# A mixture-of-experts block: gate and up weights asked for in two halves

**Trace summary.** How to read it: one execution, slowest core, us unless ns; L and a number is a source line. 1 busy time by engine, 2 the same in 40 slices (tenths; PEclk the granted TensorE clock), 3 DMA queues, 4 the chain that set the end, 5 groups by cost and what they waited for, 6 DMA issues and landing times.

```text
span 2096.0 us, 22625 instructions
## 1 busy us (share of the span) xinstructions
PE 1700.7 (81%) x7898; PEld 816.9 (39%) x7898; DVE 510.7 (24%) x1144; ACT 449.9 (21%) x880; POOL 214.6 (10%) x366
## 2 busy tenths in 40 slices
PE   5999877889989888888786499768887777878783
PEld 2444453446633333333233265444632332323331
DVE  1001355547411110111001701365610100001014
ACT  2311234534111111111111411334211111111111
POOL 0000300000011111111111000200011111111110
PEclk8999878989999999999999699869998999989897
DMA  9212453845299899999987412103689999999963
GB/s 347 78 40 81 172 190 135 312 167 211 80 407 417 351 417 418 384 417 405 417 360 270 162 42 94 67 0 124 249 348 416 414 404 409 403 405 375 412 266 141
DMA packets 144217, 566.28 MB, mean 270 GB/s; under 512 B 25178, under 2 KB 25892, under 8 KB 108708
## 3 DMA queue, kind: packets, MB, share of 16 engines
q1 hardware_dynamic: 121684, 524.61, 63.4%
q0 software_dynamic: 22464, 40.94, 5.2%
q10 hardware_dynamic: 16, 0.00, 0.0%
HBM read 614.72 MB, written 41.99 MB: 313 GB/s over the span
## 4 chain that ended last, share of the span: by engine, by line
PE 52%; DMA 30%; DVE 8%; ACT 4%; issue 3%; SPq 3%; POOL 0%; DVEq 0%; POOLq 0%; ACTq 0%
DMA wreg<-in_w_exp_up 25%; PE bank L855 18%; PE bank L424 8%; PE bank L430 7%; PE bank L716 4%; PE bank L876 4%; DMA wreg<-in_w_mod 3%; SPq L1004 2%; PE bank L400 2%; DVE areg L1866 1%; PE bank L745 1%; PE bank L843 1%; DMA vreg<-in_w_mod 1%; PE bank L409 1%; PE bank L753 1%
## 5 line engine op out<-in xcount | busy, mean ns | idle before, releaser
L855 PE MATMUL bank<-wreg,hreg 128*64 128x512 f32 x1152 | 291.8, 664 | 92.1 <-DMA wreg<-in_w_exp_up 89.5
L855 PE MATMUL bank<-qkreg,hreg 128*64 128x512 f32 x576 | 269.8, 624 | 46.4 <-issue 46.4
L855 PE MATMUL bank<-vreg,hreg 128*64 128x512 f32 x576 | 270.4, 625 | 0.0
L855 PEld LDWEIGHTS bank<-wreg,hreg 128*64 128x64 f32 x1152 | 95.1, 153 | 285.6 <-issue 285.6
L1821 DVE TENSOR_TENSOR tmp<-tmp,bank 128x256 f32<-128x256 f32 x72 | 30.3, 421 | 696.2 <-ACT tmp L1353 696.2
L1353 ACT ACTIVATE tmp<-bank 128x256 f32<-128x256 f32 x72 | 27.7, 385 | 650.2 <-PE bank L855 650.2
L855 PEld LDWEIGHTS bank<-qkreg,hreg 128*64 128x64 f32 x576 | 80.6, 144 | 215.3 <-issue 214.1
L424 PE MATMUL bank<-hreg,wreg 128*128 128x512 f32 (+2 forms) x416 | 159.8, 543 | 0.0
L430 PE MATMUL bank<-wreg,hreg 128*128 128x512 f32 (+1 forms) x384 | 158.5, 573 | 0.8 <-ACT hreg L1094 0.8
L876 PE MATMUL bank<-wreg,tmp 128*64 128x512 f32 x576 | 131.5, 597 | 24.0 <-issue 22.7
L876 PE MATMUL bank<-qkreg,tmp 128*64 128x512 f32 x288 | 130.3, 595 | 24.3 <-issue 24.3
(11 more groups left out here) (271 smaller groups left out, 1786.5 us busy)
## 6 DMA issues: line engine op xcount, KB each, us to landing
wreg<-in_w_exp_gate SPq DMA_DIRECT2D x72, 1024.0 KB
wreg<-in_w_exp_up SPq DMA_DIRECT2D x72, 1024.0 KB
wreg<-in_w_exp_down SPq DMA_DIRECT2D x72, 1024.0 KB
wreg<-in_w_mod SPq DMA_DIRECT2D x22, 2048.0 KB, 9.8
qkreg<-in_w_exp_gate SPq DMA_DIRECT2D x36, 1024.0 KB
qkreg<-in_w_exp_up SPq DMA_DIRECT2D x36, 1024.0 KB
qkreg<-in_w_exp_down SPq DMA_DIRECT2D x36, 1024.0 KB
vreg<-in_w_exp_gate SPq DMA_DIRECT2D x36, 1024.0 KB
```

Of the source, the lines that this page charges most:

```text
L855: last = mm(bank[2 + h][i * SLOTS:(i + 1) * SLOTS, :].rearrange("p (a n) -> p a n", a=2), xT[:, k, i * SLOTS:(i + 1) * SLOTS], w[i][:, :, ...
```

**Timings so far.**

| | us |
|---|---|
| median of 3 runs | 2099.92 |
| lowest and highest | 2085.35, 2104.05 |
| the profiled execution | 2097.83 |
| its span in the trace | 2096.0 |
| TensorE busy | 1700.7 (81%) |
| bytes moved | 566.28 MB, mean 270 GB/s |

**Reference program.**

```python
N_EXPERTS = 64; TOP_K = 6; D_MODEL = 1024; D_EXPERT = 256

def block_ffn(args):
    b, e = args
    rows = lax.dynamic_slice(row_tok, (b * MOE_BLOCK,), (MOE_BLOCK,))
    xb = t_pad[rows]
    hb = jax.nn.silu(xb @ w_eg[e]) * (xb @ w_eu[e])
    return hb @ w_ed[e]
...
routed = jax.ops.segment_sum(y * row_w[:, None].astype(y.dtype), row_tok,
                             num_segments=n_tok + 1)[:n_tok]
return shared + routed
```

**Modification.** The gate and up load of an expert is cut in two along k, in the middle of each partition's run: k 0 to 3 and k 4 to 7, for gate and up each. TensorE signals after the fourth k of `gate_up`, and SyncE then asks for the first halves; the second halves are asked for where the whole was. `gate_up` still waits for everything of its two experts. Some semaphores of other stages are shared between the layers with running counts.

```diff
 def gate_up(q, h, g):
     for i in range(2):
-        pe.wait_ge(sem(f"gate_up_loaded{l}_{2 * h + i}"), (g + 1) * 32)
+        pe.wait_ge(sem(f"gate_up_loaded{l}_{2 * h + i}"), (g + 1) * 64)
 ...
             last = mm(...)
+        if k == KO // 2 - 1:
+            last.then_inc(sem(f"gate_up_half{l}"), 1)
     last.then_inc(sem(f"gate_up{l}"), 1)
 ...
-def gates(e, j, cond=None):
-    for at, w in ((0, w_exp_gate), (2048, w_exp_up)):
-        sp.dma_start(slot[j][:, at:at + 2048], w[l, bass.ds(e, 1)].rearrange("o (p k) n -> p (o k n)", k=KO), cond=cond)\
-            .then_inc(sem(f"gate_up_loaded{l}_{j}"), 16)
+def gates(e, j, cond=None, halves=(0, 1)):
+    for half in halves:
+        for at, w in ((0, w_exp_gate), (2048, w_exp_up)):
+            sp.dma_start(slot[j][:, at + half * 1024:at + (half + 1) * 1024],
+                         w[l, bass.ds(e, 1)].rearrange("o (p k) n -> p (o k n)", k=KO)
+                         [:, half * 1024:(half + 1) * 1024], cond=cond)\
+                .then_inc(sem(f"gate_up_loaded{l}_{j}"), 16)
 ...
+        sp.wait_ge(sem(f"gate_up_half{l}"), g * 2 + h - 1)
+        for i in range(2):
+            gates(e[i] % SKIP, 2 * h + i, e[i] < SKIP, (0,))
         sp.wait_ge(sem(f"gate_up{l}"), g * 2 + h - 1)
         for i in range(2):
-            gates(e[i] % SKIP, 2 * h + i, e[i] < SKIP)
+            gates(e[i] % SKIP, 2 * h + i, e[i] < SKIP, (1,))
 ...
-act.wait_ge(sem(f"ret_dist{l}"), 1)
+act.wait_ge(sem("ret_dist"), l + 1)
```

More of the change, by code:

```diff
@@ L1143, in _ @@
                 chain(A(lnz, lnz, ACT.Exp, scale=-1.0))
-                A(lnz, lnz, ACT.Ln, bias=1.0).then_inc(sem(f"lnz{l}"), 1)
+                A(lnz, lnz, ACT.Ln, bias=1.0).then_inc(sem("lnz"), 1)
                 for t in range(TILES):
@@ L1208, in _ @@
                     if h >= 1:
-                        act.wait_ge(sem(f"ret_D{l}"), h)
+                        act.wait_ge(sem("ret_D"), 4 * l + h)
                     lgf, lgb, nlb, c256f, c256b = (retc[:, (l * 5 + a) * 4 + h:(l * 5 + a) * 4 + h + 1] for a in range(5))
@@ L1214, in _ @@
                     A(E4[:, 2, :], dist, ACT.Exp, scale=lgf, bias=c256f)
-                    A(E4[:, 3, :], dist, ACT.Exp, scale=nlb, bias=c256b).then_inc(sem(f"ret_E{l}"), 1)
+                    A(E4[:, 3, :], dist, ACT.Exp, scale=nlb, bias=c256b).then_inc(sem("ret_E"), 1)
                 read_outT(0)
@@ L1490, in _ @@
                     key = ("z", l, t)
-                    dve.wait_ge(sem(f"lnz{l}"), 1)
+                    dve.wait_ge(sem("lnz"), l + 1)
                     b = product(dve, key)
@@ L1550, in _ @@
                 TS(tmp[:, 0:512], dist, 0.0, None, ALU.max)
-                TS(tmp[:, 512:1024], dist, -1.0, 0.0, ALU.mult, ALU.max).then_inc(sem(f"ret_dist{l}"), 1)
+                TS(tmp[:, 512:1024], dist, -1.0, 0.0, ALU.mult, ALU.max).then_inc(sem("ret_dist"), 1)
                 D4 = tmp[:, 1024:2048].rearrange("p (a n q) -> p a n q", a=2, n=2)
@@ L1554, in _ @@
                 for h in range(4):
-                    dve.wait_ge(sem(f"ret_E{l}"), h + 1)
+                    dve.wait_ge(sem("ret_E"), 4 * l + h + 1)
                     if h:
@@ L1563, in _ @@
                     link(TT(D4[:, :, 1, :], E4[:, 0], E4[:, 1], ALU.add))
-                    dve.sem_inc(sem(f"ret_D{l}"), 1)
+                    dve.sem_inc(sem("ret_D"), 1)
                     if h == 0:
```

**Predicted.** The prediction took the DMA engines to bound the routed experts. It set 20 us lost to smaller packets against 15 to 20 us won by early asking, +2 us, and forecast 2102 us, range 2082 to 2128 us.

**After the run.** Change in run time: +0.54%.

| | before | after |
|---|---|---|
| median of 20 runs, us | 2096.83 | 2107.11 |
| lowest and highest | 2085.35, 2105.28 | 2101.20, 2120.76 |
| ratio after / before | | 1.0054, 95% interval 1.0039 to 1.0069 |
| span of the profiled execution | 2096.0 | 2099.4 |
| DMA packets of the kernel | 144217 | 181081 |

What follows compares the result with a forecast made beforehand.

Steps and rivals of the forecast that it cites:

- 20 us lost: Routed experts: smaller gate and up packets cost 23 us over some 144 experts, perhaps 20 us where DMA binds.
- 15 to 20 us won: Places where the DMA queue runs dry: 7 us at the two loop starts, 8 to 13 us at four more.
- no change above 1%: Whole kernel: time within 1% of before, chance 0.60, against 0.14 for faster and 0.26 for slower.
- the DMA engines bind in the expert loops: Routed experts, 1600 to 1650 us: DMA share 1.02 at 416 GB/s, so the DMA engines bind.
- an earlier request there brings nothing in earlier: Routed experts: two experts' transfers queue behind others, so asking half a product earlier leaves order and bytes unchanged.
- each packet costs about 10 ns whatever its size: Gate and up packets, 8 KB to 4 KB: fixed cost taken as 10 ns each, 0.16 us an expert.
- The line through two stretches of the trace before: Boot, 83 ns a packet at 1.87 KB, and experts, 216 ns at 5.54 KB: about 14 ns fixed cost.
- the boot's tiny packets: Boot stretch: its tiny packets inflate the 14 ns fixed cost a packet, so 10 was taken.
- The count of 144 experts: Expert loops: 72 transfers into two of the four slots, some 144 experts, 23 us of packet cost.
- asking early gives back 3.5 us at the start of each loop: Loop starts, layers 0 and 1: first half asked for at the middle of the 7.09 us product, 7 us together.
- The added issues on SyncE hide behind the queue: SyncE, gate and up requests: the extra issues hide behind the DMA queue; no time was charged for them.
- The strongest way named to the faster side: Whole kernel: packets have no fixed cost and all dry time comes back, 2080 us; faster by over 1%, chance 0.14.

Runs made afterwards that it cites:

- quarters: Kernel before with gate and up cut in quarters of 2 KB runs, nine transfers an expert, all asked for after the whole gate_up: 1.0314, 2162.98 us.

**Why the prediction was right in its range and missed a term.**

The prediction was 2102 us, 2082 to 2128, with a net of +2 us out of 20 us lost and 15 to 20 us won, and no change above 1% as the likeliest case. The measured time is 2107.11 us, +10 us. The main cause of the slower time is the packets: gate and up weights go in 4 KB pieces instead of 8 KB while the DMA engines are what binds, and with that alone, all else as before, the kernel took 1.0098 of its time, 22 us more. Asking early gave 18 us of the loss back, and the cut into more transfers added some 8 us.

- That the DMA engines bind in the expert loops, and that an earlier request there brings nothing in earlier, held. Their share is 1.02 or more in full stretches before and after, and from 1560 to 1640 us the halves moved 410 GB/s when all were asked for late and 409 GB/s when the first were asked for early.
- That each packet costs about 10 ns whatever its size, 20 us in all where DMA binds, held. Full stretches moved 416 GB/s with 8 KB packets, 408 with 4 KB and 395 with 2 KB, which is 8 to 9 ns a packet; the kernels with 4 KB and 2 KB runs alone took 22 and 51 us more. The line through two stretches of the trace before had given 14 ns, and 10 was nearer; that the boot's tiny packets were the reason was not tried. The count of 144 experts was too high: 16 of them were in their slot already and were not moved (the 4 KB runs added 32768 packets, 256 for each of 128 experts). With 128 experts the prediction's 10 ns give 20 us before anything is taken off for places where DMA does not bind, so part of the good fit of that term is luck. The Trainium skill, "DMA: Bandwidth & Descriptors", section "Why small descriptors are slow (HBM only)", names a fixed overhead of about 3 cycles a packet. At the 850 MHz that the page uses that is some 3.5 ns, an estimate; the runs show that there is such a cost, and that it is more than twice this size.
- That asking early gives back 3.5 us at the start of each loop held against the same kernel with all halves asked for late: the first 40 us of layer 0 and layer 1 moved 327 against 292 and 344 against 314 GB/s, 3.4 and 2.9 us at 410 GB/s. Against the kernel before, which moved 309 and 327 GB/s, only 1.7 us at each are left, though the DMA share rose from 0.78 to 0.87 and from 0.83 to 0.91: half of what early asking wins there is lost again, because 4 KB packets and above all fresh halves come in more slowly (whole matrices in 4 KB packets moved 303 and 321 GB/s there). The whole of 15 to 20 us about held too: with all halves asked for late the kernel took 1.0139 of its time, with the first halves asked for early 1.0054 and, in a second set of runs, 1.0052; that is 18 us, 12 to 15 us by the loops in the traces. How the rest beyond the starts is spread over the dry places was counted from windows and not measured place by place.
- The step that failed: "The added issues on SyncE hide behind the queue", by which the cut into more transfers was put at nothing. It costs nothing that shows where there is a queue: 410 GB/s as halves, 408 as whole matrices in the same 4 KB packets. Where the queue has run dry, which is just where the early asking is to help, the smaller transfers fill the DMA engines more slowly: in the 12 us from the first request of layer 1's loop 3.65 MB came in as halves against 4.00 MB as whole matrices, both in 4 KB packets, and in layer 0's 3.57 against 4.06 MB. Over the kernel the halves stood 8 us above the whole matrices (1.0139 against 1.0098), and quarters some 15 us above whole matrices in 2 KB packets (1.0314 against 1.0245). The prediction had no term for it. 22 us for packets, 8 for the cut and 18 won give +12 us, against 10 measured; the three come from the same four kernels and must add up but for noise, so this is no proof of its own.
- Still open: why a fresh half is slow. Its packets took 224 ns instead of 156 ns in 3 us near the start of layer 1's loop while the engines were as busy, and SyncE's requests came faster than the engines moved the bytes, so slow asking does not explain it; whether it is that half transfers read every other 4 KB of their matrix, or how few transfers are in flight, was not tried. The two starts account for 2.1 us of the 8; the rest was not placed.

The strongest way named to the faster side, packets without a cost of their own, fell with the two kernels with smaller runs.

**What to carry to other kernels.**

Before a load is cut to be asked for earlier, look at the DMA share where it lands: where it stood above 1.0 here an earlier request brought no more bytes, and what counts is whether the cut makes the contiguous runs shorter. Price that from the kernel's own trace, by the mean time of a packet in two stretches with different packet sizes, which gave 14 ns here where 8 to 9 were measured, and test it with a second dose of the same cut. An early request pays only at the places where the share falls below 1, so count those, and count them in bytes and not by the share alone. Price the cut into smaller transfers apart from the size of the packets. A cut that keeps the runs whole is not safe for that reason: the one tried here, by partitions, took 1.46 times as long.

**What the runs showed of the hardware that was not expected.**

- Loads into 64 partitions at a time ran at about 210 GB/s with the DMA engines fully busy (share 1.02), where the same gate and up weights in the same 8 KB packets into 128 partitions ran at 416 GB/s; the kernel took 1.46 times as long. Splitting a matrix by partitions, two transfers asked for one after the other, did not make the two halves run side by side.
- With all else equal, 8, 4 and 2 KB packets moved 416, 408 and 395 GB/s in full stretches of a mix in which a third of the weights always go in 4 KB packets.
- SyncE can stand in a request: up to 3.8 us for half a matrix in the changed kernel, with medians of 0.47 and 1.02 us in one slot against 0.35 and 0.37 us before. A profile then shows less waiting of SyncE for other engines (92.9 us for the gate and up products instead of 425.2), although nothing got faster. Smaller packets alone, with the same number of transfers asked for at the same points, did most of this: requests of 330 us in total instead of 128, waits of 227.6 us.
- After a dry stretch, transfers of 512 KB in 4 KB packets came in at about 250 GB/s for some 4 us, with the DMA engines busy, where transfers of 1 MB in the same packets ran at 400 GB/s from 2.4 us after the request.
